# A decoder layer on eight cores: waits for a count that the same engine has already waited for are left out

### Which function is being tuned?

```python
h = rmsnorm(x, g_mix)                                  # x: (16, 2048, 1024) float32
q_sb, k_sb, v_sb, c_q, c_kv, k_rope = split(h @ w_in)
# stick-breaking attention, 8 heads of 64
z = q_sb @ k_sb.T * 64 ** -0.5
log_keep = where(s < t, log_sigmoid(-z), 0)
a = where(s < t, exp(log_sigmoid(z) + cumsum(log_keep, reverse=True) - log_keep), 0)
o_sb = a @ v_sb
# latent attention, 8 heads of 64 + 32 (rotary), causal softmax
q = rmsnorm(c_q, g_cq) @ w_uq
kv = rmsnorm(c_kv, g_ckv) @ w_ukv
o_mla = softmax(causal(q @ k.T * 96 ** -0.5)) @ v
x = x + concat(rmsnorm(o_sb), rmsnorm(o_mla)) @ w_out
# gated FFN, 2 * 2816 channels, causal depthwise convolution of width 3
gate, val = split(conv3(rmsnorm(x, g_ffn) @ w_up) + conv_b)
x = x + (silu(gate) * val) @ w_down
return rmsnorm(x, g_final)
```

### What was edited?

A small class stands between the program and the engine. It remembers, for each semaphore, the highest count that this engine has waited for, and emits a wait only for a higher one. TensorE, ScalarE, VectorE and GpSimd get it; SyncE's program is as before. No wait is merged into another instruction, and no operation or transfer is changed or moved.

```diff
+class Gate:
+
+    def __init__(self, eng):
+        self.eng, self.had = eng, {}
+
+    def wait_ge(self, sem, count):
+        if self.had.get(sem.num, 0) < count:
+            self.had[sem.num] = count
+            self.eng.wait_ge(sem, count)
...
         def tensor_program(pe):
+            pe = Gate(pe)
             pe.wait_ge(k_cst, 32)
...
-                        ins = pe.matmul(p[:, :], lhsT=lhs, rhs=rhs, start=(i == 0), stop=(i == n - 1), skip_group_check=True)
+                        ins = pe.eng.matmul(p[:, :], lhsT=lhs, rhs=rhs, start=(i == 0), stop=(i == n - 1), skip_group_check=True)
...
         def scalar_program(act):
+            act = Gate(act)
             own = Own(act, s_act)
...
+            dve = Gate(dve)
             own = Own(dve, s_dve)
...
         def pool_program(pool):
+            pool = Gate(pool)
             own = Own(pool, s_pool)
```

More of the change, by code:

```diff
@@ L1136, in tensor_program @@
                         for i, h in enumerate(p.heads):
-                            ins = pe.matmul(ps[:, i * p.n:i * p.n + 128], lhsT=ident, rhs=mstrict if p.typ == "s" else mincl,
+                            ins = pe.eng.matmul(ps[:, i * p.n:i * p.n + 128], lhsT=ident, rhs=mstrict if p.typ == "s" else mincl,
                                             start=False, stop=True, skip_group_check=True)
@@ L1145, in tensor_program @@
                     reached(pe, "sp", p.no)
-                    ins = pe.matmul(ps[:, 0:nn], lhsT=ntri, rhs=spt[:, 0:nn], start=False, stop=True, skip_group_check=True)
+                    ins = pe.eng.matmul(ps[:, 0:nn], lhsT=ntri, rhs=spt[:, 0:nn], start=False, stop=True, skip_group_check=True)
                     skip = 128 if p.diag else 0
@@ L1152, in tensor_program @@
                         for i, h in enumerate(p.heads):
[L1153 removed]
+                            ins = pe.eng.matmul(ps[:, i * p.n + skip:(i + 1) * p.n], lhsT=nones, rhs=lks[sb_pairs[p.pr] % 2][:, h, p.lo + skip:512],
                                             start=False, stop=True, skip_group_check=True)
@@ L1166, in tensor_program @@
                             pe.wait_ge(free[bank], before_)
-                        ins = pe.matmul(banks[bank][:, p.lo:512], lhsT=vq[p.quad % NQUAD][:, p.kb % 4, h * 64:h * 64 + 128],
+                        ins = pe.eng.matmul(banks[bank][:, p.lo:512], lhsT=vq[p.quad % NQUAD][:, p.kb % 4, h * 64:h * 64 + 128],
                                         rhs=a_sb[p.no % 5][:, i * p.n:(i + 1) * p.n], start=opens, stop=True, skip_group_check=True)
@@ L1235, in copy @@
                 if scale is None:
-                    return act.activation(out=dst, in_=src, func=AF.Copy)
-                return act.activation(out=dst, in_=src, func=AF.Copy, scale=scale)
+                    return act.eng.activation(out=dst, in_=src, func=AF.Copy)
+                return act.eng.activation(out=dst, in_=src, func=AF.Copy, scale=scale)
             for step, st in zip(prog, stage_at):
@@ L1244, in scalar_program @@
                         out, ang = ((t_sin, t_as), (t_cos, t_ac))[which]
-                        act.activation(out=out[0:G * 16, :], in_=ang[0:G * 16, :], func=AF.Sin).then_inc(a_tab)
+                        act.eng.activation(out=out[0:G * 16, :], in_=ang[0:G * 16, :], func=AF.Sin).then_inc(a_tab)
                 elif kind == "e":
@@ L1252, in scalar_program @@
                             act.wait_ge(C["sp"], p.sb - 2)
-                        act.activation(out=e_sb[p.sb % 3][:, 0:nn], in_=ps[:, 0:nn], func=AF.Exp).then_inc(C["e"])
+                        act.eng.activation(out=e_sb[p.sb % 3][:, 0:nn], in_=ps[:, 0:nn], func=AF.Exp).then_inc(C["e"])
                     else:
@@ L1256, in scalar_program @@
                             av_over(act, pcs[p.no - 5])
-                        act.activation(out=a_sb[p.no % 5][:, 0:nn], in_=ps[:, 0:nn], func=AF.Exp, scale=MLA_SCALE).then_inc(free[at["z", p.no][0]])
+                        act.eng.activation(out=a_sb[p.no % 5][:, 0:nn], in_=ps[:, 0:nn], func=AF.Exp, scale=MLA_SCALE).then_inc(free[at["z", p.no][0]])
                 elif kind == "l":
@@ L1265, in scalar_program @@
                         reached(act, "lk", old.no)
-                    act.activation(out=sp_sb[p.sb % 3][:, 0:nn], in_=e_sb[p.sb % 3][:, 0:nn], func=AF.Ln, bias=1.0).then_inc(C["sp"])
+                    act.eng.activation(out=sp_sb[p.sb % 3][:, 0:nn], in_=e_sb[p.sb % 3][:, 0:nn], func=AF.Ln, bias=1.0).then_inc(C["sp"])
                 elif kind == "x":
@@ L1272, in scalar_program @@
                         av_over(act, pcs[p.no - 5])
-                    act.activation(out=a_sb[p.no % 5][:, 0:nn], in_=ps[:, 0:nn], func=AF.Exp).then_inc(free[at["cc", p.no][0]])
+                    act.eng.activation(out=a_sb[p.no % 5][:, 0:nn], in_=ps[:, 0:nn], func=AF.Exp).then_inc(free[at["cc", p.no][0]])
                 elif kind == "mu":
@@ L1278, in scalar_program @@
                     b0, b1 = is_full(act, ("om", pr["no"], 0)), is_full(act, ("om", pr["no"], 1))
-                    act.activation(out=ml_sb[0:64, :], in_=b0[64:128, :], func=AF.Ln).then_inc(free[at["om", pr["no"], 0][0]])
-                    act.activation(out=ml_sb[64:128, :], in_=b1[0:64, :], func=AF.Ln).then_inc(free[at["om", pr["no"], 1][0]])
+                    act.eng.activation(out=ml_sb[0:64, :], in_=b0[64:128, :], func=AF.Ln).then_inc(free[at["om", pr["no"], 0][0]])
+                    act.eng.activation(out=ml_sb[64:128, :], in_=b1[0:64, :], func=AF.Ln).then_inc(free[at["om", pr["no"], 1][0]])
                 elif kind == "mex":
@@ L1284, in scalar_program @@
                         is_taken(act, ("om", pr["no"], h))
-                    act.activation(out=ml_sb[:, :], in_=ml_sb[:, :], func=AF.Exp, scale=-1.0).then_inc(C["mex"])
+                    act.eng.activation(out=ml_sb[:, :], in_=ml_sb[:, :], func=AF.Exp, scale=-1.0).then_inc(C["mex"])
                 elif kind in ("evk", "evq", "evqn", "evkn", "evv", "evvm") and who(step, st) == "act":
@@ L1291, in scalar_program @@
                     tiles_done(act, k, i)
-                    act.activation(out=sq[:, 2 * i:2 * i + 2, :], in_=ob[k % 2][:, 2 * i:2 * i + 2, :], func=AF.Square).then_inc(C["sq_act"])
+                    act.eng.activation(out=sq[:, 2 * i:2 * i + 2, :], in_=ob[k % 2][:, 2 * i:2 * i + 2, :], func=AF.Square).then_inc(C["sq_act"])
                 elif kind == "ysq" and on_act(step):
@@ L1297, in scalar_program @@
                     is_taken(act, ("d", k, 2 * i + 1))
-                    act.activation(out=sq[:, 2 * i:2 * i + 2, :], in_=x1[:, 2 * i:2 * i + 2, :], func=AF.Square).then_inc(C["sq_act"])
+                    act.eng.activation(out=sq[:, 2 * i:2 * i + 2, :], in_=x1[:, 2 * i:2 * i + 2, :], func=AF.Square).then_inc(C["sq_act"])
                 elif kind == "xsq" and on_act(step):
@@ L1313, in scalar_program @@
                     p = is_full(act, key)
-                    act.activation(out=rr[n % 3][:, :], in_=p[:, :], func=AF.Ln, scale=norm_scale(key), bias=EPS).then_inc(free[at[key][0]])
+                    act.eng.activation(out=rr[n % 3][:, :], in_=p[:, :], func=AF.Ln, scale=norm_scale(key), bias=EPS).then_inc(free[at[key][0]])
                 elif kind == "nex":
@@ L1318, in scalar_program @@
                     is_taken(act, key)
-                    act.activation(out=rr[n % 3][:, :], in_=rr[n % 3][:, :], func=AF.Exp, scale=-0.5).then_inc(C["rr"])
+                    act.eng.activation(out=rr[n % 3][:, :], in_=rr[n % 3][:, :], func=AF.Exp, scale=-0.5).then_inc(C["rr"])
                 elif kind == "t0" and who(step, st) == "act":
@@ L1331, in scalar_program @@
                             reached(act, "hfix", ("hfix", k))
-                        act.activation(out=hal[b][:, cj, :], in_=p[:, 510:512], func=AF.Copy).then_inc(C["hal"])
-                    act.activation(out=yb[n % 3][:, half, :], in_=p[:, :], func=AF.Identity, scale=w2c[:, cj:cj + 1], bias=bbc[:, cj:cj + 1]).then_inc(C["t0_act"])
+                        act.eng.activation(out=hal[b][:, cj, :], in_=p[:, 510:512], func=AF.Copy).then_inc(C["hal"])
+                    act.eng.activation(out=yb[n % 3][:, half, :], in_=p[:, :], func=AF.Identity, scale=w2c[:, cj:cj + 1], bias=bbc[:, cj:cj + 1]).then_inc(C["t0_act"])
                 elif kind == "g1":
@@ L1341, in scalar_program @@
                         act.wait_ge(C["g3"], n - 1)
-                    act.activation(out=eb[n % 2][:, :], in_=yb[n % 3][:, 0, :], func=AF.Exp, scale=-1.0).then_inc(C["g1"])
+                    act.eng.activation(out=eb[n % 2][:, :], in_=yb[n % 3][:, 0, :], func=AF.Exp, scale=-1.0).then_inc(C["g1"])
                 elif kind == "g2":
@@ L1345, in scalar_program @@
                     reached(act, "g1", ("g1", step[1], step[2]))
-                    act.activation(out=eb[n % 2][:, :], in_=eb[n % 2][:, :], func=AF.Ln, bias=1.0).then_inc(C["g2"])
```

(70 more changed lines are left out.)

4 lines of the change are left out of this document (2 added, 2 removed).

### What does the profiler show before the change?

The page is one execution under the profiler, slowest core; times in us unless marked ns, Lnnn a source line. Parts: engine busy times, 40 slices in busy tenths (PEclk is TensorE's granted clock), DMA queues, the critical chain, the costliest instruction groups (busy, mean ns, idle before and its releaser), DMA issues.

```text
span 2678.8 us, 52660 instructions; the slowest of 8 cores (2664.5 to 2678.8 us)
## 1 busy us (share of the span) xinstructions
PE 2282.0 (85%) x10728; PEld 1020.3 (38%) x10728; DVE 1468.1 (55%) x2372; ACT 1876.7 (70%) x3640; POOL 739.8 (28%) x572
## 2 busy tenths in 40 slices
PE   4368869899899998989878987899898979899787
PEld 1134424344444443434333433444343433344333
DVE  2144545564575645664656455555467368634664
ACT  1046659767788897988457366877688869899463
POOL 2121125520243201341234312432034114320252
PEclk9679989999999999999989999999999989999899
DMA  8766789975434444434743564354543333332332
GB/s 169 224 188 210 176 190 218 209 242 159 155 126 154 148 156 139 135 121 149 215 136 124 188 205 141 123 171 146 166 135 123 98 127 112 98 108 78 118 122 84
DMA packets 181034, 407.73 MB, mean 152 GB/s; under 512 B 21248, under 2 KB 105728, under 8 KB 180736
## 3 DMA queue, kind: packets, MB, share of 16 engines
q1 hardware_dynamic: 173680, 378.67, 44.2%
q0 software_dynamic: 7056, 25.69, 6.0%
HBM read 354.99 MB, written 79.17 MB: 162 GB/s over the span
## 4 chain that ended last, share of the span: by engine, by line
PE 57%; DVE 12%; ACT 11%; issue 9%; DMA 7%; SPq 1%; POOL 1%; DVEq 1%; ACTq 1%; POOLq 0%
PE pb L1105 35%; PE pb L1167 7%; PE pb L1133 4%; PE pb L1130 4%; PE pb L1146 4%; PE pb L1153 3%; DVE yb L1541 3%; ACT yb L1333 3%; DVE yb L1542 2%; DMA wb<-wsl 2%; ACT eb L1346 2%; ACT eb L1342 1%; DMA gt<-pos 1%; DMA q_n<-stg 1%; DVE x L1563 1%
## 5 line engine op out<-in xcount | busy, mean ns | idle before, releaser
L1105 PE MATMUL pb<-hb,wsl 128*128 128x512 bf16 x3696 | 934.1, 391 | 147.7 <-DVE yb L1542 65.7
L1363 DVE TENSOR_TENSOR lks<-lks,sp_sb 128x512 bf16<-128x512 bf16 (+2 forms) x576 | 311.4, 545 | 554.8 <-PE pb L1153 465.7
L1105 PEld LDWEIGHTS pb<-hb,wsl 128*128 128x128 bf16 x3696 | 354.5, 99 | 593.6 <-issue 249.8
L1273 ACT ACTIVATE a_sb<-pb 128x512 bf16<-128x512 f32 (+2 forms) x576 | 332.8, 578 | 192.9 <-PE pb L1153 173.4
L1167 PE MATMUL pb<-a_sb,vq 128*128 128x512 bf16 (+3 forms) x1280 | 431.2, 352 | 13.0 <-DVE ob L1410 5.9
L1541 DVE SCALAR_TENSOR_TENSOR yb<-pb,cf_sb,yb 128x511 f32<-128x511 f32 x352 | 263.3, 748 | 235.8 <-ACT yb L1333 216.2
L1253 ACT ACTIVATE e_sb<-pb 128x512 f32<-128x512 f32 (+2 forms) x576 | 329.9, 573 | 72.5 <-PE pb L1137 60.7
L1105 PE MATMUL pb<-gt,wsl 128*128 128x512 bf16 x1408 | 353.5, 383 | 23.3 <-POOL gt L1583 14.2
L1583 POOL TENSOR_TENSOR yb<-yb 128x512 f32<-128x512 f32 x176 | 238.2, 1353 | 464.8 <-DVE yb L1363 386.1
L1266 ACT ACTIVATE sp_sb<-e_sb 128x512 bf16<-128x512 f32 (+2 forms) x576 | 349.1, 606 | 7.6 <-DVE lks L1363 4.5
L1257 ACT ACTIVATE a_sb<-pb 128x512 bf16<-128x512 f32 (+2 forms) x576 | 300.8, 584 | 35.9 <-PE pb L1137 19.4
(11 more groups left out here) (94 smaller groups left out, 2320.3 us busy)
## 6 DMA issues: line engine op xcount, KB each, us to landing
wsl<-wb SPq DMA_DIRECT2D x340, 512.0 KB, 3.8
xr<-x SPq DMA_DIRECT2D x88, 512.0 KB, 5.2
wsl<-w_all POOLq DMA_DIRECT2D x46, 512.0 KB, 9.3
wb<-wsl SPq DMA_DIRECT2D x46, 512.0 KB, 9.5
out<-x SPq DMA_DIRECT2D x32, 512.0 KB, 3.2
vq<-v_s SPq DMA_DIRECT2D x80, 192.0 KB, 3.0
vq<-v_m SPq DMA_DIRECT2D x80, 192.0 KB, 2.9
kq<-k_s SPq DMA_DIRECT2D x80, 128.0 KB, 2.8
```

The lines of the kernel that those rows point to most:

```text
L1105: ins = pe.matmul(p[:, :], lhsT=lhs, rhs=rhs, start=(i == 0), stop=(i == n - 1), skip_group_check=True)
L1273: act.activation(out=a_sb[p.no % 5][:, 0:nn], in_=ps[:, 0:nn], func=AF.Exp).then_inc(free[at["cc", p.no][0]])
L1363: return dve.tensor_tensor(out=out, in0=a, in1=b_, op=op)
```

### How long did it take before?

| | |
|---|---|
| median of 3 runs | 2682.62 us (2675.69 to 2682.95) |
| span of the profiled execution (slowest core) | 2678.8 us |
| spans of the 8 cores in it | 2664.5 to 2678.8 us |
| instructions in it | 52660 |
| mean granted TensorE clock | 0.943 to 0.946 |
| VectorE busy | 1468.1 us (55%) |
| ScalarE busy | 1876.7 us (70%) |
| GpSimd busy | 739.8 us (28%) |

### Did it help?

About level: a run takes 0.36% less time than it did.

| | before | after |
|---|---|---|
| runs beside each other, those that are compared | 2675.69 to 2682.95 us (7) | 2668.21, 2668.74, 2670.30 us (3) |
| ratio | | 0.9964, 95% interval 0.9948 to 0.9979 |
| slowest core of the profiled execution | 2678.8 us | 2667.2 us |
| mean of its eight cores | 2674.0 us | 2660.3 us |
| instructions in it | 52660 | 47143 |

The change makes the kernel 0.36% faster: 9.6 us by the ratio, 5.6 to 14 us by its interval. The mean of the eight cores of the profiled execution fell by more than the slowest core did, 13.7 us or 0.51%. In some executions of any version one die runs at a lower granted clock and the time is some per cent longer (four of the seven after, up to 2895 us), so every comparison here uses the other executions, or the cores of dies whose mean clock stayed above 0.939.

A forecast was written before the change was run, and what follows sets the result against it. The prediction took TensorE, busy for 85% of the span, to bound the kernel. 11 us from ScalarE and VectorE plus 2 or 3 us at TensorE's restarts made 13 to 14 us less: 2669 us, range 2646 to 2684 us.

The forecast's parts named there:

- ScalarE and VectorE bring the gain: Where ScalarE or VectorE holds the chain, leaving out repeated waits gives 11 us of the 13 to 14 us.
- Satisfied waits cost TensorE nothing where it is fed: Where TensorE is well fed, matmuls follow at 0.21 to 0.22 us despite waits, so leaving some out gives nothing.
- A repeated weight wait in the gap in which TensorE restarts after VectorE is worth 2 to 3 us: TensorE restarts 0.24 us after VectorE's last operation; leaving out a repeated weight wait there gives 2 or 3 us over the span.
- Waits ahead of the wait that ends last are hidden: On ScalarE and VectorE, many repeated waits run while the engine is still at work; that halves 22 us to 11 us.
- The number of waits, the share of repeated ones, and the half of them hidden: ScalarE's and VectorE's queues: some 2,600 wait steps, about 156 us with issue; one in seven repeated, 22 us; halved, 11 us.
- The way to the other side: Engines issue earlier, but TensorE meets other waits and a slightly lower granted clock: slower, 2692 us; chance of slower 0.07.

### Why was the prediction right, and which of its steps failed?

**The main cause.** The kernel is 0.36% faster because ScalarE, VectorE and GpSimd leave out waits for counts that they had already waited for; on TensorE, leaving them out brought nothing that can be measured. How the gain is shared among the three is known in part: ScalarE alone 4.4 us, VectorE alone 4.3 us. With the change on ScalarE, VectorE and GpSimd alone (2,346 waits) the cores took 13.3 us less, ratio 0.9934 (0.9906 to 0.9962); with the change on TensorE alone (3,171 waits, more than half of all) they took 0.2 us less, ratio 0.9996 (0.997 to 1.0021). The whole change measured 0.9964 (0.9948 to 0.9979).

**ScalarE and VectorE bring the gain: right, as far as it was taken apart.** The prediction put 11 of its 13 to 14 us there. Alone they brought 4.3 and 4.4 us, and with GpSimd's 118 waits 13.3 us. The forecast of 2669 us lies beside the measured 2668 to 2670 us.

**Satisfied waits cost TensorE nothing where it is fed: right for as many as there were.** With 3,171 of TensorE's waits gone the time did not change, and its matmuls in attention come every 0.22 us with or without them. It has a limit: with each repeated weight wait issued four times the cores took 21.2 us more (19.7 to 22.9).

**A repeated weight wait in the gap in which TensorE restarts after VectorE is worth 2 to 3 us: wrong.** In that gap TensorE waits for VectorE to free a PSUM bank and then, often for a count that it has already seen, for the weights. The restart does come sooner without the second wait: TensorE's first weight load starts 0.115 us instead of 0.222 us after VectorE's end. In the changed kernel that is so at 272 of 654 restarts on the eight cores, 34 a core, which is 3.6 us in sum. But it is worth nothing that can be measured: with the change on TensorE alone the cores took 0.2 us less (1.4 less to 1.1 more). With TensorE's weight wait moved ahead of the bank wait, 85 to 120 restarts a core came 0.107 us sooner, 9 to 13 us in sum, and the cores took 0.8 us less, with an interval that holds zero (2.1 less to 0.5 more). The step failed by counting a response time as path without asking what the next engine was doing: in the trace before, VectorE was at work or began within 0.1 us at 85% of 690 such restarts, and at most 169 of the 2,816 banks that TensorE fills in the up projections were waited for by the engine that reads them first. That this is why nothing came of it is a reading of the trace and was not tried by itself.

**Waits ahead of the wait that ends last are hidden: borne out on ScalarE, by the traces and by the mean of the cores.** ScalarE computes the FFN's gate as three operations in a row (exponential, logarithm, exponential), each waiting for the one before. A wait for a count it had long seen stood behind that wait, ahead of the last exponential. With this wait alone dropped (166 times), the interval from the logarithm to the exponential falls from 0.78 to 0.72 us and the cores took 4.2 us less (2.9 to 5.7). Moved one place ahead and not dropped, the interval is 0.72 us as well, and they took 3.5 us less (2.0 to 4.9). The ratios of the slowest core, 0.9987 and 0.9997, have intervals that hold 1.

**The number of waits, the share of repeated ones, and the half of them hidden: the right size by luck.** The prediction had some 2,600 wait steps of ScalarE and VectorE on the chain that ended last, one in seven of them repeated, 22 us, and half of that hidden. In the trace before, that chain holds 2,001 wait steps of the two engines, 38.6 us without the issue time behind them; with the change on the three engines alone there are 1,489 on the same core, so about one in four went. At 0.06 us each those 512 are 31 us by estimate, of which less than half came. So the number of steps was too high, the share too low and the part that reaches the end too high, and together they left 11 us, near the 13.3 us measured.

The engines' parts don't explain the whole either: VectorE alone brought 4.3 us (3.2 to 5.4), ScalarE alone 4.4 us (2.2 to 6.6), both with GpSimd 13.3 us (11.8 to 14.7). Two explanations of the remaining 4.6 us (some 2 to 7 us by the intervals) are open. GpSimd's 118 waits were not tried alone; its satisfied waits come 0.06 us apart, so by estimate they are worth up to 7 us. Or the two engines hand their work to each other in the up projection, so that a sooner result of one alone meets the other still held.

**The way to the other side: did not come.** The granted clock is 0.942 to 0.945 on the eight cores after and was 0.943 to 0.946 before.

On how such traces are read, the Trainium skill, "Perfetto Trace Analysis", section "Sequencer-only Instruction (DRAIN, etc)", says that the profile shows only the execution of such an instruction, from the moment its semaphores are satisfied. This trace agrees: each wait has 0.02 us on ScalarE and VectorE whatever came before it, and the 0.04 to 0.05 us behind it stand in the rows called issue. The same page, section "DVE / Act Engine Instruction (TENSOR_ADD, Activation, etc)", describes a wait queue and an execution queue ahead of these two engines, while the sequencer goes on to the next instruction. ScalarE's interval that is as short with the wait moved ahead as with it gone, 0.72 us, agrees with that.

### What carries over to other kernels?

Look for satisfied waits not by their number but by their place: one that stands behind the wait that ends last delays what follows by 0.06 us on ScalarE, 0.07 us on VectorE and 0.11 us on TensorE here, and one ahead of it did not lengthen the intervals measured on ScalarE and TensorE. Fix them first on the engines whose operations hand results to each other in a chain; on the engine with the most waits and the highest busy share, TensorE, leaving them out was worth nothing that can be measured. Before a quicker response is counted as gain, look at what its receiver is doing at that moment, and test engines together as well as alone: here two engines alone brought 8.7 us of the 13.3 us that they brought with a third.

### What did the runs show of the hardware that was not expected?

- From the end of VectorE's operation to TensorE's first weight load it takes 0.115 us with one wait in between, 0.222 us with two, 0.327 us with three and 0.539 us with five (medians over eight cores). Each further wait, satisfied as it is, costs 0.106 us at a restart.
- Satisfied waits of one engine that follow each other start 0.106 us apart on TensorE, 0.069 us on VectorE and 0.055 us on ScalarE, while TensorE's matmuls over 512 columns start 0.215 us apart. In the trace with weight waits issued four times, four such waits in a row pass while TensorE's matmuls go on at that pace.
- TensorE's busy time fell by about 7 us with the change on TensorE alone, on one core from 2278.2 to 2271.4 us, at the same number of matmuls and no gain in the mean of the cores. With the change on the other engines alone it was 2277.0 us on the same core while the kernel became faster. So a lower busy time of TensorE was no sign of a gain here; what lowered it is not shown.
